# Down products: two passes over three prompt tiles each, or one pass over four with two more tiles from fetched rows

## The chip, the cores and the metric

The kernel runs on one core of a Trainium2 chip. The metric is the device time of one launch in microseconds (us); lower is better. Of the kernel before there are three timed runs and one profiled execution.

## What is computed

A one-layer decoder step for a prompt of 1024 tokens (8 tiles of 128) and 8 sample tokens, width 1024. The mixer (mLSTM and retention) is untouched. The change lies in the PEER channel mixer behind it: each token picks, for each of 8 heads, 16 of 16384 experts by product keys, and sums their rows of `peer_v`, weighted by a softmax gate times the GELU of the token's product with the expert's row of `peer_u`.

```python
e_idx = jnp.take_along_axis(cand_i, top_pos, axis=-1)      # 8 heads x 16 experts per token
gate = jax.nn.softmax(top_s, axis=-1)
a = jax.nn.gelu(jnp.einsum('thkd,td->thk', u_tab[eb], xb), approximate=False)
out = jnp.einsum('thk,thkd->td', (gb * a), v_tab[eb])
x = x + out;  y = rmsnorm(x, rms_final_g)
```

## The kernel before

The experts form 128 blocks of 128. Prompt tiles 0 to 5 (768 tokens) are "dense": for each block TensorE computes the products of all 768 tokens with all 128 experts of the block, in three fp32r terms (`u_unit`, two halves of 384 columns, 48 matmuls a block), ScalarE takes the GELU into `av` and SyncE stores it to `a_dram` (`act_scratch`, 128 blocks x 128 experts x 768 tokens). Tiles 6 and 7 and the samples are "rows": Pool fetches one expert row per token and pick with an indirect DMA (128 rows of 4 KB, one per partition), 264 of them, and VectorE takes the dot product. There are 128 picks a token, so 128 fetches a tile.

The stages after the mixer, each a `nc.Block` with its engines' programs written out in order:

- top-k: scores and selection on VectorE beside blocks 0 to 21 on TensorE (`E_TOPK`);
- decode (10 blocks, `E_DECODE`): picks become expert numbers. `ORDER` lists the tiles; for the first `PET` = 7 of them TensorE sums and transposes the one-hot parts (L1534, L1538), for the last two VectorE folds them instead (L1610) and keeps `e_tok` and `gate_tok` by token;
- gates: `NSUB` = 12 chunks of 64 tokens. Two fp16 one-hot factors built on VectorE are multiplied on TensorE (L1662, 128 matmuls a chunk) into dense gates, stored to `g_dram` (`gate_scratch`); two u blocks ride along with each chunk;
- rows (blocks 56 to 127): `row_idx` is built from `e_tok` (L1843), Pool gathers rows of `peer_u` (L1750), eight for every two blocks, into an 8-slot ring, VectorE takes the dots. Near the end GELU and gates give `row_weight`, TensorE finishes the samples, and the first `NV1` = 8 rows of `peer_v` are fetched and added into `yt` (L1859);
- down (`down_phase`), the stage that is rewritten.

In the down stage a "pair" is two blocks. SyncE loads into one of four slots the pair's rows of `peer_v` (1 MB), and for three tiles (384 tokens) its activations and gates (`Pair.load`). VectorE multiplies them (`wf`, two instructions, L2070), ScalarE and VectorE split `peer_v` and `wf` into high and low fp32r parts (`v_hi` L2020, `w_hi` L2022, `v_lo` L2075 twice, `w_lo` L2079). TensorE does 36 matmuls of 512 columns (2 blocks x 3 tiles x 3 terms x 2 halves of the width; L1992, L1994, L1997) into six PSUM banks. 64 pairs for tiles 0 to 2 are followed by 64 for tiles 3 to 5, so `peer_v` is read twice. Between pairs VectorE adds two fetched rows into `yt` for tiles 6 and 7 (`add`, L2088), 248 in all; each add waits on the one before. Pool fetches them (L1946) into an 8-slot ring `y_ring`: fetch n waits until add n-8 is done (`add_done`). ScalarE's `v_hi` of pair n waits until TensorE has finished pair n-2 (`mm_done`), and VectorE, whose instructions run in program order, waits for its inputs in that order: `wf`, `v_lo`, `w_lo`, then the adds. Each tile ends with evacuation onto `x2`, a square sum, a root and a scaling (L2106 to L2122), then its store.

Of the kernel before, what the change touches and what calls it, by code (L numbers as in the profile page):

```python
# [12 lines left out]
U32 = mybir.dt.uint32  # L13
# [7 lines left out]
P = 128  # L21
D = 1024
# [88 lines left out]
class Pair:  # L111
# [9 lines left out]
    def load(self, sp, A, a_dram, g_dram, g, j):  # L121

        N = TL * P
        SG = N // SUB
        sp.dma_start(self.v[:, :, :], A["peer_v"][bass.ds(j * 2 * P, 2 * P), :].rearrange("(e p) d -> p e d", p=P)
                     ).then_inc(self.v_in, 16)
        sp.dma_start(self.a[:, :, :], a_dram[bass.ds(2 * j, 2), :, g * N:(g + 1) * N].rearrange("e p t -> p e t")
                     ).then_inc(self.a_in, 16)
        sp.dma_start(self.g[:, :, :, :], g_dram[j, :, g * SG:(g + 1) * SG]).then_inc(self.g_in, 16)


def build(nc, A, O):
    with ExitStack() as top:
# [42 lines left out]
        with ExitStack() as up:  # L176
# [1029 lines left out]
def up_phase(nc, A, own, sb, ps, sem, ident, hn, x2_dram, hs_dram, g_dram, a_dram, ys, yt, idx, wt, av, late, picks_dram, first_query, old):  # L1206
# [58 lines left out]
    with ExitStack() as both:  # L1265
# [8 lines left out]
        with ExitStack() as st, nc.Block() as block:  # L1274
# [219 lines left out]
        with ExitStack() as st, nc.Block() as block:  # L1494
# [11 lines left out]
            left = late[:, 6 * NT * K8:6 * NT * K8 + DENSE]  # L1506
            e3T = sb(st, "e3T", [P, 3, DENSE + NS])
# [4 lines left out]
            ORDER = [*range(TG), NC, *range(TG, NC)]  # L1512
            PET = TG + 1
# [55 lines left out]
            def _(dve):  # L1569
# [19 lines left out]
                for i, t in enumerate(ORDER):  # L1589
                    b, r = i % 2, rows(t)  # L1590
                    if i >= 2:
                        dve.wait_ge(t_done, i - 1)
# [14 lines left out]
                    if i >= PET:  # L1607
# [4 lines left out]
                        v.tensor_tensor(e_tok[:, t - TG], oh[:, b, 0], oh[:, b, 1], ALU.add)  # L1612
                        v.tensor_copy(gate_tok[:, (t - TG) * NK:(t - TG + 1) * NK], gt[:, t, :])
# [3 lines left out]
                ch.mark(v.tensor_copy(e3s[:, :, :], e3T[:, :, DENSE:DENSE + NS]))  # L1617
# [110 lines left out]
    with ExitStack() as st, nc.Block() as block:  # L1728
# [48 lines left out]
        def _(sp):  # L1777
# [13 lines left out]
            for s in range(2):  # L1791
                Pair(sem, s, late[:, s * SLOT:(s + 1) * SLOT]).load(sp, A, a_dram, g_dram, 0, s)
# [461 lines left out]
```

## Time and profile before

| | us |
|---|---|
| timed runs: median of 3 (lowest to highest) | 3260.46 (3257.35 to 3261.04) |
| profiled execution, span | 3256.3 |
| TensorE busy | 3153.1 (97%) |
| VectorE busy | 2404.6 (74%) |
| ScalarE busy | 994.9 (31%) |
| Pool busy | 745.5 (23%) |
| moved by DMA | 754.30 MB |

A busy figure is the time in which the engine has an instruction running; the issuing of DMAs on SyncE and ScalarE is not in it, Pool's indirect DMAs are. By the starts of their first instructions, the gate stage runs from 1265 to 1566 us, the rows stage to 2193 us, the down stage to the end at 3256.3 us. The page's division of the span by engine is an average over stages with different limits.

### The profile page before, as it was taken

How to read it: one execution, taken by the hardware profiler on the slowest of the kernel's cores; microseconds unless marked ns; L12 is line 12 of the kernel's file. 1: busy time of each engine (PE TensorE's matmuls, PEld its weight loads, DVE VectorE, ACT ScalarE, POOL GpSimd, SP SyncE). 2: the span in 40 equal slices, each digit the busy share in tenths (PEclk: the TensorE clock that was granted, in tenths of full speed). 3: DMA queues.
4: the chain of work that ended last, by engine and by line, in shares of the span. 5: the costliest groups of instructions: out<-in, count | busy, mean ns of one | idle time of the engine just before them, and what ended most of it. 6: DMA issues, size and time to landing. Idle time of an engine off the chain costs nothing. (4 is left out here: it accounts for less than half of the span.)

```text
span 3256.3 us, 49375 instructions
## 1 busy us (share of the span) xinstructions
PE 3153.1 (97%) x17258; PEld 2783.8 (85%) x17258; DVE 2404.6 (74%) x5108; ACT 994.9 (31%) x1487; POOL 745.5 (23%) x565
## 2 busy tenths in 40 slices
PE   7999999799999999999999999989999999999998
PEld 5777777578999899999999999977888888888887
DVE  5666555445999867999577777747888888888886
ACT  4323333222222123444222222223333334333333
POOL 0000000000000000000376656634333333433330
PEclk8999999899999999999999999999999999999999
DMA  4111110222221122877999999979999999999993
GB/s 163 40 44 58 58 41 27 92 91 96 72 72 53 64 91 86 254 248 240 330 416 376 367 360 360 360 286 404 376 353 352 354 350 394 385 352 356 355 351 139
DMA packets 324580, 754.30 MB, mean 232 GB/s; under 512 B 22456, under 2 KB 154044, under 8 KB 323312
## 3 DMA queue, kind: packets, MB, share of 16 engines
q1 hardware_dynamic: 145024, 408.29, 34.2%
q0 software_dynamic: 79776, 290.00, 23.5%
q10 hardware_dynamic: 99664, 54.56, 5.7%
q8 instruction: 60, 0.98, 0.1%
q14 instruction: 56, 0.46, 0.0%
HBM read 637.82 MB, written 114.95 MB: 231 GB/s over the span
## 5 line engine op out<-in xcount | busy, mean ns | idle before, releaser
L1251 PE MATMUL u_p<-hn_hi,u_hi 128*128 128x384 f32 x2048 | 701.4, 342 | 13.8 <-DVE u_lo L1240 8.0
L1252 PE MATMUL u_p<-hn_lo,u_hi 128*128 128x384 f32 x2048 | 694.5, 339 | 0.0
L1253 PE MATMUL u_p<-hn_hi,u_lo 128*128 128x384 f32 x2048 | 694.2, 339 | 0.0
L1750 POOL DMA_INDIRECT s_ring<-in_peer_u,row_idx x264 | 335.3, 1270 | 1168.2 <-DVE row_idx L1843 962.9
L1946 POOL DMA_INDIRECT y_ring<-in_peer_v,row_idx x248 | 369.1, 1488 | 621.8 <-DVE yt L2088 571.6
L1992 PE MATMUL y_p<-v_hi,w_hi 128*128 128x512 f32 x1536 | 474.5, 390 | 10.5 <-DVE w_lo L2079 10.5
L1997 PE MATMUL y_p<-v_hi,w_lo 128*128 128x512 f32 x1536 | 473.8, 390 | 0.0
L1994 PE MATMUL y_p<-v_lo,w_hi 128*128 128x512 f32 x1536 | 473.7, 390 | 0.0
L1251 PEld LDWEIGHTS u_p<-hn_hi,u_hi 128*128 128x128 f32 x2048 | 387.2, 189 | 16.1 <-DVE u_lo L1240 8.9
L1253 PEld LDWEIGHTS u_p<-hn_hi,u_lo 128*128 128x128 f32 x2048 | 387.6, 189 | 0.0
L1252 PEld LDWEIGHTS u_p<-hn_lo,u_hi 128*128 128x128 f32 x2048 | 387.5, 189 | 0.0
L1260 ACT ACTIVATE act_tile<-u_p 128x384 f32<-128x384 f32 x256 | 125.8, 491 | 838.1 <-PE u_p L1253 838.1
L1992 PEld LDWEIGHTS y_p<-v_hi,w_hi 128*128 128x128 f32 x1536 | 288.8, 188 | 71.4 <-DVE v_lo L2075 8.6
L1851 DVE CUSTOM_DVE_ANT_0 s_junk<-s_ring,s_hr 128x1024 f32<-128x1024 f32 x256 | 313.4, 1224 | 39.0 <-DMA s_ring<-in_peer_u,row_idx 12.3
L1994 PEld LDWEIGHTS y_p<-v_lo,w_hi 128*128 128x128 f32 x1536 | 289.1, 188 | 60.2
L1997 PEld LDWEIGHTS y_p<-v_hi,w_lo 128*128 128x128 f32 x1536 | 288.9, 188 | 60.1
L2088 DVE SCALAR_TENSOR_TENSOR yt<-y_ring,row_weight,yt 128x1024 f32<-128x1024 f32 x248 | 317.8, 1282 | 24.2 <-DMA y_ring<-in_peer_v,row_idx 7.0
L1240 DVE TENSOR_TENSOR u_lo<-u_raw,u_hi 128x1024 fp32r<-128x1024 f32 x128 | 156.3, 1221 | 189.6 <-ACT u_hi L1236 189.6
L411 PE MATMUL pp<-late_r,xn_hi 128*128 128x512 f32 x512 | 221.8, 433 | 17.7 <-DMA ident<-in_ident 12.6
L2020 ACT ACTIVATE v_hi<-late 128x1024 fp32r<-128x1024 f32 x128 | 129.1, 1056 | 336.7 <-PE y_p L1997 333.4
L2020 ACT ACTIVATE v_hi<-down_raw 128x1024 fp32r<-128x1024 f32 x128 | 128.6, 1052 | 327.4 <-PE y_p L1997 327.4
L2075 DVE TENSOR_TENSOR v_lo<-down_raw,v_hi 128x1024 fp32r<-128x1024 f32 x128 | 151.0, 1221 | 85.2 <-ACT v_hi L2020 85.2
(349 smaller groups left out, 4651.5 us busy)
## 6 DMA issues: line engine op xcount, KB each, us to landing
u_raw<-in_peer_ut SPq DMA_DIRECT2D x128, 512.0 KB, 7.7
late<-in_peer_v SPq DMA_DIRECT2D x64, 1024.0 KB, 7.0
down_raw<-in_peer_v SPq DMA_DIRECT2D x64, 1024.0 KB, 7.1
act_scratch<-act_tile SPq DMA_DIRECT2D x128, 384.0 KB, 5.1
gate_scratch<-gbuf ACTq DMA_DIRECT2D x6, 4096.0 KB, 16.4
gate_scratch<-late ACTq DMA_DIRECT2D x6, 4096.0 KB, 20.9
late<-act_scratch SPq DMA_DIRECT2D x64, 384.0 KB, 7.5
late<-gate_scratch SPq DMA_DIRECT2D x64, 384.0 KB, 9.1
```

The lines of the kernel that those rows point to most:

```text
L411: mm(dst, xh[:, k, tok], wh[:, k, :], start=(k == 0), stop=False)
L1251: mm(b, uh[:, s, k, :], hn_hi[:, k, t], start=(k == 0), stop=False)
L1252: mm(b, uh[:, s, k, :], hn_lo[:, k, t], start=False, stop=False)
L1253: last = mm(b, ul[:, s, k, :], hn_hi[:, k, t], start=False, stop=(k == ND - 1))
L1750: nc.gpsimd.indirect_dma_start(out=ring[:, s, :], out_offset=None, in_=src, in_offset=bass.IndirectOffsetOnAxis(ap=idx[:, column:column + ...
L1851: v.tensor_tensor_reduce(junk[:, :], ring[:, n % RING, :], h, 1.0, 0.0, ALU.mult, ALU.add, dots[:, n:n + 1]).then_inc(dot_done, 1)
L1946: nc.gpsimd.indirect_dma_start(out=ring[:, n % RING, :], out_offset=None, in_=A["peer_v"], in_offset=bass.IndirectOffsetOnAxis(ap=idx[:, N ...
L1992: mm(py[t][i][:, :], wh[:, s, e, tok], vh[:, s, e, i * 512:(i + 1) * 512], start=a, stop=False)
L1994: mm(py[t][i][:, :], wh[:, s, e, tok], vl[:, s, e, i * 512:(i + 1) * 512], start=False, stop=False)
L1997: done = mm(py[t][i][:, :], wl[:, s, e, tok], vh[:, s, e, i * 512:(i + 1) * 512], start=False, stop=z)
L2020: ac(vh[:, s, e, :], slot[r].v[:, e, :], ACT.Copy).then_inc(vhi_done, 1)
L2088: v.scalar_tensor_tensor(yt[:, t, :], ring[:, n, :], wt[:, bass.ds(column, 1)], yt[:, t, :], ALU.mult, ALU.add).then_inc(add_done, 1)
```

## The change

Only tiles 0 to 3 go through the down products, in one pass of 64 pairs: 512 tokens a pair, 48 matmuls into all eight PSUM banks. Tiles 4 and 5 keep their dense up products (the `u_unit` halves stay 384 columns), but their down sums are made from fetched rows like those of tiles 6 and 7. Their activations are picked out of `a_dram` one value per token and pick: for each of 256 columns Pool issues an indirect DMA of 128 single floats (`pick`), whose index is expert x 768 + token. Their gates stay by token in `gate_tok`, for which the decode stage folds four tiles on VectorE and transposes five on TensorE. The gate stage has 8 chunks for 12, so the rows stage takes over eight u blocks and starts at block 48. `NV1` is 40: 40 of the row adds are done in the rows stage, 472 in the down stage. There VectorE does eight adds behind each of the pairs 1 to 59, and none behind pairs 60 to 63. Pool issues, from its eighth fetch on, seven picks for every eight fetches until the 256 picks are out. The five row tiles are normalised during the last four pairs, the four product tiles one by one at the end. The final load of `y_late` and the constant `tok` are new.

The diff, cut to its core:

```diff
 NU = NG + NS
-NV1 = 8
-TL = TG // 2
+NV1 = 40
+TV = 4
+VD = TV * P
+GV = NC - TV
+NG2 = GV * P - NG
+TL = TV
 CH = DENSE // 2
-NSUB = DENSE // SUB
+NSUB = VD // SUB
...
         N = TL * P
-        SG = N // SUB
         sp.dma_start(self.v[:, :, :], A["peer_v"][bass.ds(j * 2 * P, 2 * P), :].rearrange("(e p) d -> p e d", p=P)
                      ).then_inc(self.v_in, 16)
-        sp.dma_start(self.a[:, :, :], a_dram[bass.ds(2 * j, 2), :, g * N:(g + 1) * N].rearrange("e p t -> p e t")
+        sp.dma_start(self.a[:, :, :], a_dram[bass.ds(2 * j, 2), :, 0:N].rearrange("e p t -> p e t")
                      ).then_inc(self.a_in, 16)
-        sp.dma_start(self.g[:, :, :, :], g_dram[j, :, g * SG:(g + 1) * SG]).then_inc(self.g_in, 16)
+        sp.dma_start(self.g[:, :, :, :], g_dram[j]).then_inc(self.g_in, 16)
...
-            ORDER = [*range(TG), NC, *range(TG, NC)]
-            PET = TG + 1
+            ORDER = [*range(TV), NC, *range(TG, NC), *range(TV, TG)]
+            PET = TV + 1
...
-                    if i >= 2:
+                    if 2 <= i < PET + 2:
...
+                        q = i - PET
+                        v.tensor_tensor(e_tok[:, q], oh[:, b, 0], oh[:, b, 1], ALU.add)
+                        v.tensor_copy(gate_tok[:, q * NK:(q + 1) * NK], gt[:, t, :])
...
-            for t in range(GT):
-                v.scalar_tensor_tensor(idx_f[:, t * NK:(t + 1) * NK], e_tok[:, t, 0, :], float(NK), e_tok[:, t, 1, :],
+            for t in range(GV):
...
+            dve.wait_ge(idxf_done, GV + 1)
+            v.tensor_copy(idx[:, 0:NU], idx_f[:, 0:NU]).then_inc(idx_done, 1)
+            for q in range(GV - GT):
+                at = NU + q * NK
+                v.tensor_scalar(idx_f[:, NG2 + at:NG2 + at + NK], idx_f[:, at:at + NK], float(DENSE), tok[:, q:q + 1],
+                                ALU.mult, ALU.add).then_inc(idxf_done, 1)
+            dve.wait_ge(idxf_done, 2 * GV - GT + 1)
+            v.tensor_copy(idx[:, NU:], idx_f[:, NU:]).then_inc(idx_done, 1)
...
+    NADD = NG + NG2 - NV1
+    QADD = (NADD // RING + 1) // SLOTS
+    PER = 7
...
+        FIRST = [NC, *range(TG, NC), *range(TV, TG)]
...
+            acts = a_dram.rearrange("e p (t o) -> (e p t) o", o=1)
+
+            def pick(c):
+                nc.gpsimd.indirect_dma_start(
+                    out=picked[:, c:c + 1], out_offset=None, in_=acts,
+                    in_offset=bass.IndirectOffsetOnAxis(ap=idx[:, NU + NG2 + c:NU + NG2 + c + 1], axis=0)
+                ).then_inc(act_in[c // SUB], 16)
+
             pool.wait_ge(vhi_done, 1)
-            for n in range(NG - NV1):
+            for n in range(NADD):
                 if n >= RING:
                     pool.wait_ge(add_done, n - RING + 1)
+                c = NV1 + n if NV1 + n < NG else NU + NV1 + n - NG
                 nc.gpsimd.indirect_dma_start(
                     out=ring[:, n % RING, :], out_offset=None, in_=A["peer_v"],
-                    in_offset=bass.IndirectOffsetOnAxis(ap=idx[:, NV1 + n:NV1 + n + 1], axis=0)
-                ).then_inc(row_in[n % RING], 16)
+                    in_offset=bass.IndirectOffsetOnAxis(ap=idx[:, c:c + 1], axis=0)).then_inc(row_in[n % RING], 16)
+                if n == RING - 1:
+                    for p in range(2):
+                        pool.wait_ge(a_out[p], 16 * (NK // 2))
+                if n >= RING - 1:
+                    for c in range((n - RING + 1) * PER // RING, (n - RING + 2) * PER // RING):
+                        if c < NG2:
+                            pick(c)
...
+            with sp.Fori(1, 3) as q:
                 for s in range(SLOTS):
-                    reload(sp, 0, SLOTS * q + s, s)
-            for g in range(2):
-                sp.dma_start(y[:, g], x2_dram[g * N:(g + 1) * N, :].rearrange("(t p) d -> p t d", p=P)).then_inc(x_in, 16)
+                    reload(sp, SLOTS * q + s, s)
+            sp.dma_start(y[:, :, :], x2_dram[0:N, :].rearrange("(t p) d -> p t d", p=P)).then_inc(x_in, 16)
+            sp.dma_start(y2[:, :, :], x2_dram[N:DENSE, :].rearrange("(t p) d -> p t d", p=P)).then_inc(x2_in, 16)
...
+            pair(0, 0, first=True)
+            with pe.Fori(0, NP // 2 - 1) as i:
+                pair(2 * i + 1, 1)
+                pair(2 * i + 2, 0)
+            pair(NP - 1, 1, last=True)
...
+            q = NQ - 1
+            pair(SLOTS * q, 0, q)
+            act.wait_ge(add_done, NADD)
+            for n, t in enumerate(FIRST):
+                square(t, n)
...
+            for t in range(TL):
+                act.wait_ge(ev_done, 2 * t + 2)
+                square(t, len(FIRST) + t)
+                act.wait_ge(ms_done, t + 2)
+                ac(rstd[:, t:t + 1], ss[:, t:t + 1], ACT.Sqrt).then_inc(root_done, 1)
...
+            def adds(q, r, t):
+
+                for k in range(RING):
+                    dve.wait_ge(row_in[k], 16 * SLOTS * q + 16 * r)
+                    done = RING * SLOTS * q + RING * (r - 1) + k
+                    if not (isinstance(q, int) and done == 0):
+                        dve.wait_ge(add_done, done)
+                    column = RING * SLOTS * q + RING * (r - 1) + k + NV1
+                    into = row_of(FIRST[t + 1])
+                    v.scalar_tensor_tensor(into, ring[:, k, :], wt[:, bass.ds(column, 1)], into, ALU.mult,
+                                           ALU.add).then_inc(add_done, 1)
...
+            def weights(t):
+                c = slice((t - GT) * NK, (t - GT + 1) * NK)
+                dve.wait_ge(x2_in, 16)
+                for i in range(c.start // SUB, c.stop // SUB):
+                    dve.wait_ge(act_in[i], 16 * SUB)
+                w = slice(t * NK, (t + 1) * NK)
+                v.tensor_tensor(wt[:, w], picked[:, c], gate_tok[:, w], ALU.mult).then_inc(wt_done, 1)
+                dve.wait_ge(wt_done, t - GT + 1)
...
+            for t in range(GV):
+                if t >= GT:
+                    weights(t)
+                if t == 0:
+                    four(0, 0, fresh=True)
+                with dve.Fori(QT[t - 1] if t else 1, QT[t]) as q:
+                    four(q, t)
+            q = NQ - 1
+            pair(SLOTS * q, 0, q)
+            pair(SLOTS * q + 1, 1, q)
+            mean(slice(TL, NT), len(FIRST))
+            pair(SLOTS * q + 2, 2, q)
+            inverse(slice(TL, NT), 1)
+            pair(SLOTS * q + 3, 3, q)
+            for t in FIRST:
+                scale(t, 1)
             for t in range(TL):
+                evacuate(t)
+                mean(slice(t, t + 1), len(FIRST) + t + 1)
+                inverse(slice(t, t + 1), t + 2)
+                scale(t, t + 2)
```

## Rows read from the trace of the kernel before

**Rows 1.** Stretches: engine busy us (instructions), then TensorE's granted clock, DMA share, GB/s
```profile
1600.00:1700.00 100.00, 100.00 (x572) 100.00 (x571) 73.42 (x109) 23.93 (x36) 63.84 (x51) 1.00 1.00 396
...
2300.00:2500.00 200.00, 200.00 (x884) 165.58 (x884) 162.28 (x172) 68.67 (x75) 71.46 (x50) 1.00 0.95 357
```
**Rows 2.** Waits of the down stage, 2190 to 3256 us: total, times, longest
```profile
POOL y_ring L1946 <- DVE yt L2088: 571.6, 119, 10.1
```
**Rows 3.** VectorE, groups by shape over the whole span: busy us, mean ns, idle before
```profile
L2079 DVE TENSOR_TENSOR w_lo<-wf,w_hi 128x768 fp32r<-128x768 f32 x128 | 121.8, 952 | 0.0
L2070 DVE TENSOR_TENSOR wf<-late 128x384 f32<-128x384 f32 x128 | 65.3, 552 | 0.1
```
**Rows 4.** VectorE in order of time, one full cycle of a pair: start, us
```profile
2213.51 1.02 DVE L2070 TENSOR_TENSOR wf<-down_raw 128x384 f32<-128x384 f32 x2
2214.45 2.36 DVE L2075 TENSOR_TENSOR v_lo<-down_raw,v_hi 128x1024 fp32r<-128x1024 f32 x2
2216.72 0.95 DVE L2079 TENSOR_TENSOR w_lo<-wf,w_hi 128x768 fp32r<-128x768 f32 x1
2217.59 2.67 DVE L2088 SCALAR_TENSOR_TENSOR yt<-y_ring,row_weight,yt 128x1024 f32<-128x1024 f32 x2
2220.18 1.02 DVE L2070 TENSOR_TENSOR wf<-down_raw 128x384 f32<-128x384 f32 x2
```
**Rows 5.** Pool in order of time: start, us, [idle before, releaser]
```profile
1574.31 0.94 POOL L1750 DMA_INDIRECT s_ring<-in_peer_u,row_idx  x1 [0.31 <-issue]
...
1632.51 1.08 POOL L1750 DMA_INDIRECT s_ring<-in_peer_u,row_idx  x1 [0.31 <-issue]
...
1670.60 1.43 POOL L1750 DMA_INDIRECT s_ring<-in_peer_u,row_idx  x1 [0.30 <-issue]
...
2194.41 1.80 POOL L1946 DMA_INDIRECT y_ring<-in_peer_v,row_idx  x1 [9.97 <-ACT v_hi L2020]
...
2212.48 1.93 POOL L1946 DMA_INDIRECT y_ring<-in_peer_v,row_idx  x1 [0.65 <-DVE yt L2088]
```
**Rows 6.** Ten microseconds inside that Pool run, columns as in rows 1
```profile
1650.00:1660.00 10.00, 10.00 (x59) 10.00 (x58) 8.49 (x13) 2.05 (x3) 8.02 (x7) 1.00 1.03 420
```
**Rows 7.** VectorE and Pool at the same moment of the down stage
```profile
2741.32 2.67 DVE L2088 SCALAR_TENSOR_TENSOR yt<-y_ring,row_weight,yt 128x1024 f32<-128x1024 f32 x2
2743.91 1.02 DVE L2070 TENSOR_TENSOR wf<-down_raw 128x384 f32<-128x384 f32 x2
...
2742.87 1.94 POOL L1946 DMA_INDIRECT y_ring<-in_peer_v,row_idx  x1 [4.81 <-DVE yt L2088]
```
**Rows 8.** A stretch with backlog in the DMA queues, and one after idle TensorE
```profile
2280.00:2290.00 10.00, 10.00 (x46) 8.29 (x45) 8.49 (x10) 2.74 (x3) 2.91 (x2) 1.00 1.03 404
...
2195.00:2200.00 5.00, 2.45 (x6) 2.02 (x7) 2.40 (x3) 2.71 (x4) 4.08 (x4) 0.50 1.03 408
```
**Rows 9.** DMA queues over the span: packets, MB, share of 16 engines; one issue group's landing
```profile
q0 software_dynamic: 79776, 290.00, 23.5%
q10 hardware_dynamic: 99664, 54.56, 5.7%
...
y_ring<-in_peer_v,row_idx POOLq DMA_INDIRECT x248, 7.6
```
**Rows 10.** TensorE groups: the gate stage, 1272 to 1560 us, then the decode stage
```profile
L1251 PE MATMUL u_p<-hn_hi,u_hi 128*128 128x384 f32 x376 | 131.0, 348 | 0.0
...
L1662 PE MATMUL g_p<-one 128*128 128x128 f16 x1499 | 94.9, 219 | 0.0
...
L1534 PE MATMUL d_t<-d_ident,d_oh 128*128 128x128 bf16 (+1 forms) x224 | 12.7, 211 | 0.0
```
**Rows 11.** VectorE folding one tile in the decode stage
```profile
1243.43 2.41 DVE L1610 TENSOR_TENSOR d_oh<-d_oh 128x2048 bf16<-128x2048 bf16 x3
```
**Rows 12.** The end, VectorE in order of time
```profile
3242.89 1.29 DVE L2106 TENSOR_TENSOR y_rows<-y_p,y_rows 128x512 f32<-128x512 f32 x2 [5.11 <-PE y_p L1997]
...
3251.99 1.28 DVE L2122 SCALAR_TENSOR_TENSOR y_rows<-y_rows,y_rstd,g_final 128x1024 f32<-128x1024 f32 x1
```

More of the change, by code:

```diff
@@ L1901, in down_phase @@
     NQ = NP // SLOTS
-    QA = (NG - NV1) // RING
-    QT = (NK - NV1) // RING
+    NADD = NG + NG2 - NV1
+    QADD = (NADD // RING + 1) // SLOTS
+    QT = [((t + 1) * NK - NV1) // RING // SLOTS + 1 for t in range(GV)]
+    assert NADD == RING * (SLOTS * QADD - 1) and QT[-1] == QADD == NQ - 1
+    assert all(((t + 1) * NK - NV1) // RING == SLOTS * QT[t] - 1 for t in range(GV))
+    PER = 7
     with ExitStack() as st, nc.Block() as block:
@@ L1922, in down_phase @@
-        FINISH = [[*range(TL), TL, TL + 1], [TL, *range(TL)]]
-        def row_of(g, i):
-            if i < TL:
-                return y[:, g, i, :]
-            return ys[:, :] if i > TL else yt[:, g, :]
-        def out_rows(g, i):
-            t = TL * g + i if i < TL else NC if i > TL else TG + g
-            return slice(t * P, t * P + rows(t))
-        def reload(sp, g, j, s):
-            n = NP * g + j
+        act_in = [sem(f"y_act_in{i}") for i in range(NG2 // SUB)]
+        x_in, x2_in, gf_in, ones_set, wf_done, whi_done, wlo_done, vhi_done, vlo_done, mm_done, tile_done, ev_done, sq_done, ms_done, \
+            root_done, rstd_done, y_done, y_out, add_done, wt_done = (
+                sem("y_" + n) for n in ("x_in", "x2_in", "gf_in", "ones", "wf", "whi", "wlo", "vhi", "vlo", "mm", "tile", "ev", "sq",
+                                        "ms", "root", "rstd", "done", "out", "add", "wt"))
@@ L1978, in _, with pair @@
             mm = nc.tensor.matmul
-            def pair(g, j, s, first=False, last=False):
-                n = NP * g + j
+            def pair(n, s, first=False, last=False):
                 pe.wait_ge(vlo_done, 2 * n + 2)
@@ L1986, in pair @@
                 for e, t in by_tile if last else by_expert:
-                    if first and e == 0 and g:
-                        pe.wait_ge(ev_done, 2 * t + 2)
                     tok = slice(t * P, (t + 1) * P)
@@ L1998, in pair @@
                                   start=False, stop=z)
-                    if z and t < TL - 1:
+                    if z:
                         done.then_inc(tile_done, 1)
-                done.then_inc(mm_done, 1)
-            for g in range(2):
-                pair(g, 0, 0, first=True)
-                with pe.Fori(0, NP // 2 - 1) as i:
-                    pair(g, 2 * i + 1, 1)
-                    pair(g, 2 * i + 2, 0)
-                pair(g, NP - 1, 1, last=True)
+                if not last:
+                    done.then_inc(mm_done, 1)
+            pair(0, 0, first=True)
[3 more added lines that the diff above has]
+            pair(NP - 1, 1, last=True)
         @block.scalar
@@ L2093, in four @@
                     pair(SLOTS * q + r, r, q, fresh)
-                    if t is not None:
-                        add(q, r, t)
-            def evacuate(g, t):
-                if t == 0:
-                    dve.wait_ge(x_in, 32)
-                if t < TL - 1:
-                    dve.wait_ge(tile_done, (TL - 1) * g + t + 1)
-                else:
-                    dve.wait_ge(mm_done, NP * (g + 1))
+                    if not (fresh and r == 0):
+                        adds(q, r, t)
+            def weights(t):
[6 more added lines that the diff above has]
+                dve.wait_ge(wt_done, t - GT + 1)
```

184 lines of the change are left out of this document (62 added, 122 removed).

## Prediction

> **What bounds the kernel now.** I read the stretches first, then the waits, then each engine in order of time. In the rows stage and in the down stage TensorE is busy without a break at its higher clock, 2.4 GHz (granted 1.00) [rows 1]: 572 matmuls of 384 columns in 100 us are 0.175 us each, 884 of 512 columns in 200 us are 0.226 us each. A pair is 36 x 0.226 = 8.1 us, and 128 pairs are 1042 us of the 1063 us from the start of the down stage (2193.0) to the end. The others wait: Pool stands idle for 571.6 us until an add frees a slot [rows 2]. VectorE is the next: a pair's work and two adds take from 2213.51 to 2220.18, 6.67 us of the 8.1 [rows 4]. DMA is third: between 8.1 us pairs the queues moved 357 GB/s, and 404 to 420 while there was a backlog [rows 1, 6, 8]. So the question is what a third less TensorE work uncovers.
>
> **The sum.** The profiled execution's span is 3256.3 us; the median of the timed runs is 3260.46, 4.2 more, which I carry over.
>
> TensorE, down stage: 64 x 48 matmuls for 128 x 36. A pair takes 48 x 0.226 = 10.9 us, 64 of them 695 us: 347 us leave TensorE.
>
> VectorE, down stage: starts of instructions give 0.94 for two `wf`, 2.27 for two `v_lo`, 0.87 for `w_lo` [rows 4]. `wf` grows from 384 to 512 columns and `w_lo` from 768 to 1024; 384 more columns cost 952 - 552 = 400 ns [rows 3], so 128 more cost 0.13 (twice) and 256 more 0.27: 1.21 + 2.27 + 1.14 = 4.6 us. Adds wait for one another. The pair of adds occupies 2.59 us, two instructions of 1.28 that together last 2.67, so they start 1.39 apart [rows 4]; eight take 7 x 1.39 + 1.20 = 10.9. A pair with adds is 15.5 us of VectorE, more than TensorE's 10.9. TensorE is no longer the bound: it would idle 4.7 us a pair.
>
> DMA, down stage, per pair: 1.05 MB of `peer_v`, 0.52 of activations, 0.52 of gates, eight fetches of 0.52: 6.29 MB, which at 404 GB/s [rows 8] is 15.6 us. That is level with VectorE; I take 15.6 for pairs with eight fetches and no picks.
> The Trainium skill (DMA: Bandwidth & Descriptors, Specifications) puts HBM at about 358 GB/s per core. By that the pair would be 17.6 us and the 22 pairs below 44 us longer. The backlog rows stand above it, so I don't use it.
>
> Pool, down stage: this is what the change loads most. An indirect DMA costs Pool 0.94 us plus 0.30 between two when VectorE is idle, 1.24 in all; beside a busy VectorE it takes longer [rows 5]. The reason stands in [rows 7]: a fetch starts at 2742.87 inside the second add, which ends at 2743.99, and finishes 0.82 after that; it waited for the running VectorE instruction to end. VectorE itself is not held: it goes on at 2743.91, again 2.59 after its first add. From 1632.51 to 1670.60 Pool issued 23 fetches and one plain DMA without waiting for anyone, beside a VectorE busy 0.85: 38.1 us, 1.6 each [rows 5, 6]. The first ten fetches of the down stage, 2194.41 to 2212.48, took 1.81 each [rows 5].
> The new program wants 300 fetches (minus the seven before the first pick, 293 with picks between) and 256 picks before picks end: 549 Pool DMAs counted from the eighth fetch, some 37 pairs' worth, 15 per pair. No row shows a pick of single floats. Its 128 indices and 128 descriptors are as many as a fetch's, so I give it a fetch's Pool time. Bounds of one: 1.24 (VectorE never in the way) and 1.81. At 1.6 beside 0.85 busy and 1.24 beside none, a VectorE busy 15.5 of some 22 us (0.7) gives 1.54; as only every second DMA is followed by an add I take 1.5. Then 15 x 1.5 = 22.5 us a pair, above VectorE's 15.5, DMA's 15.6 and TensorE's 10.9: **Pool sets the pace while picks last**, 549 x 1.5 = 824 us (681 to 994).
> After that 472 - 296 = 176 adds remain, 22 pairs at 15.6 = 343 us. Pool is no bound there: one fetch per add of 1.39, rows land 7.6 us after issue [rows 9], and 4.6 us of pair work plus seven adds (14.3 us) lie before the last slot's row is needed.
>
> The tail: pairs 60 to 63 have no adds. `w_lo` of pair 60 comes 4.6 us behind the last add; three pairs on TensorE are 32.6; the first tile of pair 63 is ready 2.7 into it. ScalarE's five squares and VectorE's five scalings (1.28 each [rows 12]) lie beside TensorE. The four tiles are then finished one after the other: three took 3.0 each up to the start of the last scaling [rows 12], where a scaling overlapped the next tile's square; now they don't overlap, so 3.0 + 1.3 = 4.3 each, 17.2, and 3.0 from the last scaling's end to the end as now. 4.6 + 32.6 + 2.7 + 17.2 + 3.0 = 60 us.
>
> The down stage, first fetch 1.4 us in as now: 1.4 + 824 + 343 + 60 = 1228, for 1063: **+165 us**. (The first seven fetches come before the count; at 1.5 they are 11 us, which the first adds would need anyway, and the last adds' lag behind the picks is counted in the 176. I leave them out; they belong to the upper side.)
>
> Earlier stages. Gates: in 288 us stood 3 x 376 u matmuls at 0.175 and 1499 of the gates [rows 10], so a gate matmul is (288 - 197) / 1499 = 0.06 us. Four chunks of 128 fall away: -31 us. Their eight u blocks only move, at the same TensorE price, and VectorE and DMA are under TensorE there (4 fetches a block as now [rows 1]). Decode: two tiles' transposes leave TensorE (12.7 / 7 = 1.8 each [rows 10]), two more folds of 2.41 come to VectorE [rows 11], which the u blocks wait for through `u_lo`: between -4 and +4, I take 0. The 32 adds moved into the rows stage make VectorE 2 x 1.14 + 8 x 1.39 = 13.4 of the 16.8 us of two blocks: hidden; if not, at most 4 x 8 x 1.39 = 44. SyncE issues 64 x 3 loads for 128 x 3 and waits, as now, for slots three pairs ahead: nothing. Index arithmetic, `weights` (a wait for picks issued some 60 fetches before) and `y_late`: nothing seen, a few us.
>
> Sum: 3256.3 + 165 - 31 = 3390, plus 4.2: **3394 us, 4% slower**.
>
> **Rivals.** *Picks are cheap for Pool, VectorE and DMA bound.* For: Pool's time may go with bytes, and no row has a four-byte pick. Against: the descriptors are as many. It decides when a pick costs Pool under (15.6 - 8 x 1.24) / 7 = 0.8 us. Then the first adds start 10 us in as now, 59 groups at 15.6 end at 926, plus 60: 986 us, -77 - 31: 3152 us. This is the side on which the change is faster.
> *Pool at its floor.* If a waiting VectorE is hardly ever in the way, 549 x 1.24 = 681: 143 less, 3251 us; up to 1.37 a DMA it is 3322.
> *Small packets fill the DMA engines, or Pool is at 1.8.* 256 picks are 2048 packets per engine. q0's packets took 0.235 x 16 x 3256 / 79776 = 0.154 us, q10's 0.030 [rows 9]. At 0.030 they are 61 us; at 0.154, 314. The bytes of the 37 pairs, 230 MB, need 572: 886 for 824, 3456 us. Pool at 1.81 gives 3394 + 170 = 3564.
> *TensorE falls to 1.2 GHz in its pauses.* After 8 us without matmuls the granted clock was 0.50 [rows 8]. A whole pair at that is 21.7 us, still under 22.5; in the 22 later pairs it could cost up to 6.1 each, 134, but there the pause is 4.7 us and a busy TensorE got its clock back; I expect under 20. It is part of the upper side.
> *VectorE held by Pool.* A mechanism of its own: if every Pool DMA stopped VectorE for 0.94 us, a pair would be 15.5 + 15 x 0.94 = 29.6 us, 37 pairs 1095, and the 22 later ones 7.5 longer each: 3394 + 271 + 165 = 3830 us. [rows 7] speak against it. The Trainium skill (SBUF — State Buffer, SBUF: two separate sides) calls the port pair that both share an exclusive lock, held by whoever starts first for the whole instruction; [rows 7] agree for Pool's side and not for VectorE's.
> *The change doesn't do what it says* (the pass isn't limited by fetches because picks run late and `weights` stalls): picks 0 to 127 are issued by fetch 153 and wanted at 216; unlikely.
>
> **How the numbers follow.** The forecast (1.37 to 1.65 a Pool DMA, 3322 to 3476) gets 0.50; cheap picks 0.12; Pool's floor, 3251 to 3322, 0.13; packets, clock or slow Pool, 3476 to 3564, 0.20; VectorE held 0.03; doesn't do it 0.02. The range 3250 to 3500 holds the forecast, the floor and the near part of the slow cases. A measurement here can tell 0.2% (6.5 us) from no change. Faster: 0.12 and a little of the floor, 0.15; within 0.2%: 0.04; slower: 0.81.
>
> **What would show it.** In the first 37 pairs: Pool without idle time but the 0.30 between DMAs, 15 of them in 22 us; VectorE waiting for `y_ring` rows; TensorE waiting for `w_lo`, 11 us a pair. Later: adds 1.39 apart, DMA at 404 GB/s. Gate stage 31 us shorter. It is wrong if picks take Pool well under 0.9 us, or if VectorE never waits for rows.

## The result, and the profile after

| | before | after |
|---|---|---|
| timed runs, median (lowest to highest), us | 3258.93 (3257.35 to 3261.04) | 3384.0 (3379.42 to 3389.05) |
| profiled execution, span, us | 3256.3 | 3377.6 |
| TensorE / VectorE / Pool busy, us | 3153.1 / 2404.6 / 745.5 | 2887.9 / 2429.0 / 1264.1 |

The ratio is 1.039 (95% interval 1.0369 to 1.041): the kernel became 3.9% slower, 3384 us where 3394 was forecast. (The median before is of four runs here.) TensorE lost 265 us of work and Pool gained 519. The stretches, columns as in [rows 1], the first while picks are issued, the second after them:

```profile
2300.00:2400.00 100.00, 55.70 (x201) 43.63 (x200) 69.61 (x62) 14.76 (x15) 79.58 (x68) 0.79 0.87 308
3100.00:3200.00 100.00, 81.05 (x301) 63.96 (x300) 93.46 (x82) 17.83 (x18) 62.88 (x51) 0.87 1.01 393
```

TensorE, without a pause in [rows 1], is busy 56 and 81 us of 100. In the first stretch Pool issues 68 DMAs in 100 us, 1.47 each, busy 79.6; the other 20.4 us are the 0.30 between two of them. In the second VectorE is busy 93.5, and DMA has its backlog. The waits of the down stage (total, times, longest):

```profile
PE y_p L2016 <- DVE w_lo L2099: 393.3, 60, 13.7
DVE yt L2110 <- DMA y_ring<-in_peer_v,row_idx: 171.1, 86, 5.2
POOL y_ring L1972 <- issue: 133.8, 439, 0.3
POOL y_ring L1972 <- DVE y_late L2110: 82.6, 25, 4.7
POOL picked_act L1962 <- issue: 78.1, 256, 0.3
DVE y_late L2110 <- DMA y_ring<-in_peer_v,row_idx: 66.2, 27, 5.7
```

[rows 2] had Pool waiting 571.6 us for adds. Now 82.6 are left, all but 0.6 of them after the last pick. VectorE waits for fetched rows 237 us, TensorE for VectorE's `w_lo` 393. A stretch of Pool and the same moment on VectorE (start, us):

```profile
2416.81 1.85 POOL L1962 DMA_INDIRECT picked_act<-act_scratch,row_idx  x1 [0.30 <-issue]
2418.96 0.93 POOL L1972 DMA_INDIRECT y_ring<-in_peer_v,row_idx  x1 [0.30 <-issue]
2420.20 1.98 POOL L1962 DMA_INDIRECT picked_act<-act_scratch,row_idx  x1 [0.30 <-issue]
2422.48 0.94 POOL L1972 DMA_INDIRECT y_ring<-in_peer_v,row_idx  x1 [0.31 <-issue]
2423.73 0.94 POOL L1962 DMA_INDIRECT picked_act<-act_scratch,row_idx  x1 [0.30 <-issue]
...
2416.55 1.28 DVE L2110 SCALAR_TENSOR_TENSOR yt<-y_ring,row_weight,yt 128x1024 f32<-128x1024 f32 x1 [0.86 <-DMA y_ring<-in_peer_v,row_idx]
2417.75 1.29 DVE L2090 TENSOR_TENSOR wf<-late 128x512 f32<-128x512 f32 x2
2418.96 2.40 DVE L2095 TENSOR_TENSOR v_lo<-late,v_hi 128x1024 fp32r<-128x1024 f32 x2
```

A pick of 128 floats costs Pool what a fetch of 128 rows costs: 0.94 where nothing is in the way, both here and there. The pick at 2416.81 waits for the add that ends at 2417.83 and is done 0.83 later; the one at 2420.20 waits for the second `v_lo`, which ends at 2421.36, and is done 0.82 later. This holds throughout: of the 547 Pool DMAs from the first pick to the last, 272 took more than 1 us, and every one of these ended 0.82 us (within 0.04) behind the end of a VectorE instruction; for 197 of them that was one behind which VectorE paused.

The later pairs, VectorE in order of time:

```profile
3030.71 1.29 DVE L2090 TENSOR_TENSOR wf<-down_raw 128x512 f32<-128x512 f32 x2
3031.92 2.39 DVE L2095 TENSOR_TENSOR v_lo<-down_raw,v_hi 128x1024 fp32r<-128x1024 f32 x2
3034.23 1.21 DVE L2099 TENSOR_TENSOR w_lo<-wf,w_hi 128x1024 fp32r<-128x1024 f32 x1
3035.36 11.28 DVE L2110 SCALAR_TENSOR_TENSOR y_late<-y_ring,row_weight,y_late 128x1024 f32<-128x1024 f32 x8
3046.56 1.29 DVE L2090 TENSOR_TENSOR wf<-down_raw 128x512 f32<-128x512 f32 x2
```

A pair is 15.85 us of VectorE without a gap: 4.65 for the products and 11.2 for eight adds, which start 1.43 apart, for 1.39 in the forecast. That isn't Pool's doing. The last eight adds run when Pool has issued its last fetch (over at 3302.98) and take as long; in the kernel before, 107 of the 124 pairs of adds are 1.42 or 1.43 apart too, here with Pool idle since 3175.36:

```profile
3302.04 0.94 POOL L1972 DMA_INDIRECT y_ring<-in_peer_v,row_idx  x1 [0.30 <-issue]
3305.49 11.29 DVE L2110 SCALAR_TENSOR_TENSOR y_late<-y_ring,row_weight,y_late 128x1024 f32<-128x1024 f32 x8
...
3178.70 2.71 DVE L2088 SCALAR_TENSOR_TENSOR yt<-y_ring,row_weight,yt 128x1024 f32<-128x1024 f32 x2
```

(the last line is of the kernel before; the pair in [rows 4] took 2.67.)

### The profile page after: what moved, and what is told of

It is laid out like the page before. It is cut to its first block and busy times, and to the rows that moved or that the text cites. A ratio compares the mean times of both kernels' runs of the same rounds, so it can differ in the third digit from the quotient of the medians.

```text
span 3377.6 us, 43979 instructions
## 1 busy us (share of the span) xinstructions
PE 2887.9 (86%) x15144; PEld 2533.8 (75%) x15144; DVE 2429.0 (72%) x4929; ACT 799.9 (24%) x1229; POOL 1264.1 (37%) x1077
## 5 line engine op out<-in xcount | busy, mean ns | idle before, releaser
L2016 PE MATMUL y_p<-v_hi,w_hi 128*128 128x512 f32 x1024 | 369.9, 446 | 393.3 <-DVE w_lo L2099 393.3
L1972 POOL DMA_INDIRECT y_ring<-in_peer_v,row_idx x472 | 544.2, 1153 | 236.4 <-issue 133.8
L2016 PEld LDWEIGHTS y_p<-v_hi,w_hi 128*128 128x128 f32 x1024 | 216.6, 218 | 462.3 <-DVE w_lo L2099 411.9
L2110 DVE SCALAR_TENSOR_TENSOR y_late<-y_ring,row_weight,y_late 128x1024 f32<-128x1024 f32 x256 | 329.0, 1285 | 95.0 <-DMA y_ring<-in_peer_v,row_idx 66.2
L2018 PE MATMUL y_p<-v_lo,w_hi 128*128 128x512 f32 x1024 | 352.6, 429 | 0.0
L2021 PE MATMUL y_p<-v_hi,w_lo 128*128 128x512 f32 x1024 | 347.9, 424 | 0.0
L1962 POOL DMA_INDIRECT picked_act<-act_scratch,row_idx x256 | 308.4, 1205 | 78.1 <-issue 78.1
L2046 ACT ACTIVATE w_hi<-wf 128x1024 fp32r<-128x1024 f32 x64 | 67.6, 1057 | 973.4 <-DVE wf L2090 973.4
L2018 PEld LDWEIGHTS y_p<-v_lo,w_hi 128*128 128x128 f32 x1024 | 218.4, 213 | 51.7
L2021 PEld LDWEIGHTS y_p<-v_hi,w_lo 128*128 128x128 f32 x1024 | 215.0, 210 | 50.0
L415 PE MATMUL pp<-late_r,xn_hi 128*128 128x512 f32 x512 | 220.4, 431 | 16.5 <-DMA ident<-in_ident 12.1
```

The lines of the kernel that those rows point to most:

```text
L415: mm(dst, xh[:, k, tok], wh[:, k, :], start=(k == 0), stop=False)
L1962: nc.gpsimd.indirect_dma_start(out=picked[:, c:c + 1], out_offset=None, in_=acts, in_offset=bass.IndirectOffsetOnAxis(ap=idx[:, NU + NG2 + ...
L1972: nc.gpsimd.indirect_dma_start(out=ring[:, n % RING, :], out_offset=None, in_=A["peer_v"], in_offset=bass.IndirectOffsetOnAxis(ap=idx[:, c ...
L2016: mm(py[t][i][:, :], wh[:, s, e, tok], vh[:, s, e, i * 512:(i + 1) * 512], start=a, stop=False)
L2018: mm(py[t][i][:, :], wh[:, s, e, tok], vl[:, s, e, i * 512:(i + 1) * 512], start=False, stop=False)
L2021: done = mm(py[t][i][:, :], wl[:, s, e, tok], vh[:, s, e, i * 512:(i + 1) * 512], start=False, stop=z)
```

## The experiments

The theory: in the first 37 pairs Pool's serial list of indirect DMAs is the bound, and in the later 22 VectorE with DMA close below. The rivals: each pick has a fixed price wherever it lies; TensorE's clock; DMA. Every kernel but one is the changed kernel with one edit; the diffs are cut to their core. Stretch A is from the first pick to the last, by Pool's starts; stretch B from the last pick to the start of the last add. All are from the profiled executions; the number of Pool DMAs in A follows from the order in `pick`, and "us each" is A over that number, the 0.30 and any waiting included.

| edit | ratio to before (95%) | A, us | Pool DMAs, us each | VectorE busy in A | B, us |
|---|---|---|---|---|---|
| none | 1.039 (1.0369-1.041) | 797.8 | 547, 1.46 | 0.69 | 349 |
| no picks | 0.9754 (0.9728-0.9779) | | | | |
| half the picks | 0.9892 (0.9864-0.992) | 639.6 | 418, 1.53 | 0.84 | 352 |
| 14 picks per 8 fetches | 1.0543 (1.0517-1.057) | 559.4 | 402, 1.39 | 0.50 | 638 |
| 6 picks per 8 fetches | 1.0397 (1.0369-1.0424) | 879.1 | 596, 1.48 | 0.72 | 257 |
| no TensorE term `v_lo` | 1.0325 (1.0305-1.0345) | 792.0 | 547, 1.45 | 0.69 | 347 |
| adds of 128 columns | 1.0164 (1.0144-1.0184) | 734.7 | 547, 1.34 | 0.37 | 336 |
| half of `v_lo` | 1.0258 (1.0233-1.0283) | 770.5 | 547, 1.41 | 0.67 | 337 |
| an eighth of the activations | 1.0359 (1.0334-1.0383) | 794.9 | 547, 1.45 | 0.69 | 346 |
| both of these | 1.0191 (1.0167-1.0215) | 755.6 | 547, 1.38 | 0.68 | 324 |
| `v_lo` in two instructions | 1.0308 (1.0286-1.033) | 765.5 | 547, 1.40 | 0.73 | 353 |
| adds in two instructions | 1.0617 (1.0581-1.0654) | 815.9 | 547, 1.49 | 0.70 | 417 |

**Without the picks.**

```diff
                 if n >= RING - 1:
                     for c in range((n - RING + 1) * PER // RING, (n - RING + 2) * PER // RING):
-                        if c < NG2:
-                            pick(c)
+                        pass
...
```

> The changed kernel without its 256 picks: the picked activations are filled with ones by VectorE, so the sums of tiles 4 and 5 are left wrong in that factor; fetches, adds and products stay. Theory (Pool's count of indirect DMAs sets the pace of the first 37 pairs, 15 of them at 1.46 us against 15.85 us of VectorE): with 8 fetches a pair Pool needs 11.7 us, so all 59 groups of adds run at the late pace of 15.85 us. The down stage is then 12 + 59 x 15.85 + 61 = 1008 us for 1225: the time falls by 217 us to about 3167, 0.972 of the kernel before. Rival (the pace of the first 37 pairs is that of fetched rows in HBM, of low TensorE clock, or of anything else that isn't the picks): the time stays within 60 us of 3384.

3182.4 us, 202 less, where 217 were expected and the rival allowed 60. The 256 picks cost about 200 us, more than the whole slowdown. The rest of the change, alone, is 2.5% faster than the kernel before, but it leaves out a factor of two tiles and so isn't a kernel to use. The time is 15 us above the forecast because the groups of adds came 16.2 us apart on average (first 2166.56, 59th 3107.76): most are 15.85 apart, but the first three gaps between groups are 22.7, 19.6 and 18.5 us and two near 2300 are 18.6. VectorE's waits for fetched rows, 23.7 us in all, lie there, while the DMA queues had a backlog (408 GB/s). That DMA held these groups is read from the trace; no run tests it:

```profile
2200.00:2300.00 100.00, 77.17 (x290) 60.86 (x289) 88.92 (x78) 17.83 (x18) 57.32 (x48) 0.88 1.03 408
2700.00:2800.00 100.00, 77.46 (x303) 61.59 (x302) 93.22 (x83) 17.83 (x18) 61.59 (x52) 0.90 1.01 395
```

**Half the picks, and picks twice as dense.** Two edits that part Pool's count from a fixed price.

```diff
-                        if c < NG2:
+                        if c < NG2 and c % 2 == 0:
...
```

> The changed kernel with every second pick left out (128 of 256; the others' factor is one, so tiles 4 and 5 are left wrong there), placed as before among the fetches. Theory (Pool's queue is serial and is the bound only while its sum is above VectorE's): 293 fetches + 128 picks at 1.46 us are 615 us for 802, just above the 586 us that 37 groups of adds need by themselves; so the time falls by 187 us, to about 3197. Rival (each pick costs the same extra time wherever it lies, (802 - 586) / 256 = 0.84 us, as packets in the DMA engines or as a hold on VectorE would): half of the 217 us, to about 3276.

```diff
-    PER = 7
+    PER = 14
```

> The changed kernel with the picks twice as dense: fourteen for every eight fetches, so that all are issued within the first 154 fetches. Nothing is left out. Theory (Pool's count): 147 fetches + 256 picks at 1.46 us are 588 us, then 472 - 154 + 3 = 321 adds in groups of 15.85 us, 636 us, for 802 + 349: the time rises by 73 us to about 3457, as Pool's cover by VectorE's adds is used for fewer pairs. Rival (each pick has a fixed extra price of 0.84 us, wherever it lies): no change, 3384 within 10 us.

With half the picks 3225.4 us: 159 of the 202 us are gone for half the picks. A fixed price gives half, 101; the count gave 187. What was missing is in A: its DMAs came 1.53 apart, not 1.46, beside a VectorE that now waits little. Of the 0.07, 0.03 is Pool waiting for a free slot (12 us in all), which it doesn't do in the changed kernel; its DMAs proper cost 1.50. Packed twice as dense, the picks give +51 us (3434.8), where a fixed price gave none and the count +73; B is 638 us as worked out (636), and A is shorter, 1.39 a DMA beside a VectorE busy 0.50. So the picks cost what Pool's list exceeds VectorE's by, and not a price each. But Pool's price moves with what VectorE does:

```profile
2170.00:2690.00 520.00, 387.25 (x1440) 305.55 (x1439) 442.99 (x389) 89.01 (x91) 404.13 (x342) 0.87 0.99 374
...
2170.00:2690.00 520.00, 240.68 (x860) 189.61 (x858) 256.90 (x224) 51.25 (x53) 406.30 (x374) 0.72 0.68 224
```

(the same 520 us, first with half the picks, then with the dense ones: 342 Pool DMAs beside a VectorE busy 443 us, 374 beside 257.)

**TensorE a third lighter.**

```diff
-                    for i in range(2):
-                        mm(py[t][i][:, :], wh[:, s, e, tok], vl[:, s, e, i * 512:(i + 1) * 512], start=False,
-                           stop=False)
```

> The changed kernel without the TensorE term of high w by low v: 32 matmuls a pair for 48 (the sums lose that term; VectorE still computes low v). Theory (TensorE isn't on the path while adds last, whatever its clock): a pair takes it 7.2 us for 10.9, which is seen only in the last three pairs and in the first tile of the last: -3 x 3.6 - 0.9 = -12 us, to about 3372, less if low v or the loads are late there. Rival (the granted clock of 0.76 to 0.79 puts TensorE on the path: 48 x 0.226 / 0.77 = 14.1 us of a 15.85 or 22 us pair, in series with VectorE's w_lo): a third of its time leaves most pairs, 4.7 us each, more than 100 us.

3367.2 us, 17 less, where 12 were expected and the rival allowed 100 and more. In the profiles the part behind the last add is 8 us shorter, A 6 and B 2. TensorE at a granted clock of 0.79 isn't on the path of the pairs with adds.

**The picks in the kernel before.**

```diff
...
+                if n >= RING - 1:
+                    for _ in range(2 if n % 16 == 15 else 1):
+                        nc.gpsimd.indirect_dma_start(
+                            out=picked[:, at:at + 1], out_offset=None, in_=acts,
+                            in_offset=bass.IndirectOffsetOnAxis(ap=idx[:, at:at + 1], axis=0)).then_inc(act_in, 16)
+                        at += 1
...
```

> The kernel before with 256 picks of single floats added to Pool's list in its down stage, one behind each fetch from the eighth on and a second behind every sixteenth; their values are used by nobody, and nothing is left out. Theory (a pick costs only Pool's time, 1.46 us, and Pool has 571.6 us of waiting for adds there): 256 x 1.46 = 374 us fit in, TensorE stays the bound: no change within 5 us of 3259. Rival (a pick takes something from the others wherever it lies, 0.84 us each, by packets or by a hold on VectorE): up to 215 us more, less the slack of 1.4 us a pair that VectorE has, so 3259 + 40 at the least.

The ratio is 1.0005 (0.9989 to 1.0021): the same 256 picks cost nothing where Pool had time. They took more of it than expected:

```profile
L1950 POOL DMA_INDIRECT y_ring<-in_peer_v,row_idx x248 | 424.6, 1712 | 150.8 <-DVE yt L2103 93.6 <-issue 46.0 <-ACT v_hi L2035 11.2
L1959 POOL DMA_INDIRECT picked_act<-act_scratch,row_idx x256 | 344.6, 1346 | 78.1 <-issue 78.1
```

Pool's wait for adds fell from 571.6 us [rows 2] to 93.6, by 478 for 256 picks. With 0.30 between two, a DMA is 1.83 us here ((424.6 + 344.6) / 504 + 0.30), as in the start of [rows 5]; with half the picks in the changed kernel, beside a VectorE as busy (0.84 there, 0.83 here), it was 1.50.

**Narrow adds: what VectorE does to Pool's price.**

```diff
-                    v.scalar_tensor_tensor(into, ring[:, k, :], wt[:, bass.ds(column, 1)], into, ALU.mult,
+                    v.scalar_tensor_tensor(into[:, 0:P], ring[:, k, 0:P], wt[:, bass.ds(column, 1)], into[:, 0:P], ALU.mult,
```

> The changed kernel with each add of the down stage over 128 of the row's 1024 columns (the other columns of tiles 6, 7, 4 and 5 and of the samples lack those rows); fetches, picks and waits stay. Theory (a Pool DMA costs 1.24 us plus what it waits for a running VectorE instruction, so its price goes with VectorE's busy share: 1.46 at 0.69 busy in the changed kernel, 1.53 at 0.85 with half the picks, 1.39 at 0.49 with the picks twice as dense, about 1.24 + 0.32 x share): an add takes about 0.3 us for 1.4, VectorE is busy 7 us of some 20, a share of 0.34, so 1.35 a DMA: 547 x 1.35 = 738 us for 798, -60. In the 22 later pairs DMA at 404 GB/s binds, 15.6 for 15.85: -5. Together about 3319. Rival (the price above 1.24 is Pool's own, in its descriptors or in the DMA queue): 0 to -5 us, 3380.

3309.2 us. A is 63 us shorter (60 expected), at 1.34 a DMA: half of Pool's excess over 1.24 goes with the adds' width alone. B is 336 us, 15.3 a pair: with VectorE busy only half the time DMA is what is left to bind, at 408 GB/s:

```profile
3010.00:3210.00 200.00, 157.74 (x624) 125.19 (x624) 94.32 (x169) 38.64 (x40) 101.26 (x104) 0.89 1.03 408
```

**Half of low v, few activations, and both: what binds the later pairs.**

```diff
-                    v.tensor_tensor(vl[:, s, e, :], slot[r].v[:, e, :], vh[:, s, e, :].bitcast(F32),
+                    w = D if fresh else D // 2
+                    v.tensor_tensor(vl[:, s, e, 0:w], slot[r].v[:, e, 0:w], vh[:, s, e, 0:w].bitcast(F32),
```

> The changed kernel with low v computed for 512 of the 1024 columns from the fifth pair on (the other half is left as it was in the first pairs). VectorE's part of a pair falls by 2 x 0.53 = 1.07 us. Theory (VectorE binds the 22 later pairs, Pool the first 37): the later pairs 22 x 1.07 = -23 us, and a VectorE busy 0.64 for 0.69 makes a Pool DMA 0.015 us cheaper, -8 us: about 3353. Rival (DMA binds the later pairs: 6.29 MB at 404 GB/s are 15.6 us of the 15.85): -8 and -5, about 3371.

```diff
...
-            slot[s].load(sp, A, a_dram, g_dram, n)
+            slot[s].load(sp, A, a_dram, g_dram, n, SUB)
```

> The changed kernel in which, from the fifth pair on, a pair's activations are loaded for 64 of its 512 tokens (the others keep those of a pair before, so the products are left wrong). The bytes of a pair with eight fetches fall from 6.29 to 5.83 MB, 14.4 us at 404 GB/s. Theory (VectorE binds the later pairs, Pool the first): no change within 5 us of 3384. Rival (DMA binds the later pairs): VectorE can take over only where it is ready sooner, so up to 22 x 1.2 = -26 us; a rival by which DMA also slows Pool in the first pairs would show more than that.

> The changed kernel with both of the last two edits: low v for 512 of 1024 columns and activations for 64 of 512 tokens, from the fifth pair on (sums left wrong in both). Theory that VectorE alone binds the later pairs: the same as with the low v edit alone, about 3353. If VectorE and DMA stand level there (15.85 and 15.6), neither edit alone gives all of its price and both together do: 14.8 us a pair for VectorE, 14.4 for DMA, 22 x 1.07 = -23 and -8 for Pool: 3353, with the low v edit alone at 3371.

3340.6, 3376.2 and 3317.5 us. In B the first edit gave 12 us of its 23 (15.3 a pair, DMA at 408 GB/s), the second 3 of up to 26, both together 25 (14.7 a pair). VectorE binds the later pairs at 15.85 and DMA stands at 15.3 right below it. The misses lie in A: half of `v_lo` took 27 us off it where 8 were expected, the small loads alone 3, both 42. That the last is more than the sum isn't explained.

**Shorter instructions.**

```diff
-                    v.tensor_tensor(vl[:, s, e, :], slot[r].v[:, e, :], vh[:, s, e, :].bitcast(F32),
-                                    ALU.subtract).then_inc(vlo_done, 1)
+                    for i in range(2):
+                        d = slice(i * 512, (i + 1) * 512)
+                        done = v.tensor_tensor(vl[:, s, e, d], slot[r].v[:, e, d], vh[:, s, e, d].bitcast(F32),
+                                               ALU.subtract)
+                    done.then_inc(vlo_done, 1)
```

> The changed kernel with each low v of 1024 columns computed as two instructions of 512; nothing is left out. The edit that halved its work cut the first 37 pairs by 27 us, where a price of Pool's that goes with VectorE's busy share gave 8. Theory (Pool's DMA waits for the end of the instruction that VectorE is running, so its price goes with the length of the instructions): with halves of 0.55 us for 1.13 a part of those 27 us comes without less work: 10 to 20 us off the first 37 pairs, +3 us in the later 22 (two more instructions, 0.06 us each): about 3370. Rival (VectorE's work, not its instructions' length): 0 to +5 us.

```diff
...
-                    if not (isinstance(q, int) and done == 0):
-                        dve.wait_ge(add_done, done)
...
-                    v.scalar_tensor_tensor(into, ring[:, k, :], wt[:, bass.ds(column, 1)], into, ALU.mult,
-                                           ALU.add).then_inc(add_done, 1)
+                    for i in range(2):
+                        if not (isinstance(q, int) and done == 0):
+                            dve.wait_ge((half_done, add_done)[i], done)
+                        d = slice(i * 512, (i + 1) * 512)
+                        v.scalar_tensor_tensor(into[:, d], ring[:, k, d], wt[:, bass.ds(column, 1)], into[:, d],
+                                                      ALU.mult, ALU.add).then_inc((half_done, add_done)[i], 1)
```

> The changed kernel with each add of 1024 columns done as two of 512, each waiting only for the same half of the add before; nothing is left out. Two effects. The wait between dependent adds falls away: 2 x 0.6 = 1.2 to 1.25 us for 1.43, VectorE's pair 14.2 for 15.85, where DMA takes over at 15.3 (6.29 MB at 408 GB/s): the later pairs -12 us. Theory (Pool waits for the end of the running instruction, so halves of 0.6 us make its DMAs cheaper): 1.46 falls to about 1.40 in the first 37 pairs, -30 us: about 3342. Rival (VectorE's busy share sets Pool's price): a share lower by a tenth gives 0.02 us a DMA, -10 us: about 3362.

The first gave 3355.8 us: A 32 us shorter at 1.40 a DMA, with VectorE's work slightly up. So the 27 us above need no saving of work: shorter instructions alone give as much. Whether their length or their number does it isn't parted. The second was expected to be the best of the kernels that leave nothing out, and is the slowest of all, 3461.4 us. VectorE and Pool in a later pair:

```profile
3199.56 10.69 DVE L2113 SCALAR_TENSOR_TENSOR y_late<-y_ring,row_weight,y_late 128x512 f32<-128x512 f32 x16
3210.16 1.28 DVE L2091 TENSOR_TENSOR wf<-down_raw 128x512 f32<-128x512 f32 x2
3211.37 2.35 DVE L2096 TENSOR_TENSOR v_lo<-down_raw,v_hi 128x1024 fp32r<-128x1024 f32 x2
3213.64 1.21 DVE L2100 TENSOR_TENSOR w_lo<-wf,w_hi 128x1024 fp32r<-128x1024 f32 x1
3223.31 9.37 DVE L2113 SCALAR_TENSOR_TENSOR y_late<-y_ring,row_weight,y_late 128x512 f32<-128x512 f32 x14 [8.46 <-DMA y_ring<-in_peer_v,row_idx]
...
3201.24 14.43 POOL L1973 DMA_INDIRECT y_ring<-in_peer_v,row_idx  x1 [0.78 <-DVE y_late L2113]
3215.97 0.93 POOL L1973 DMA_INDIRECT y_ring<-in_peer_v,row_idx  x1 [0.30 <-issue]
```

Eight adds did fall from 11.3 to 10.7 us. But a fetch that Pool began at 3201.24, in the middle of them, ended 14.43 us later, 0.82 after the end of `w_lo` at 3214.85. In the meantime VectorE ran the rest of its 16 halves, `wf`, `v_lo` and `w_lo` without a gap, and Pool didn't get in between any two of them. Then the rows were missing, and VectorE waited 8.46 us. 36 Pool DMAs of that kernel took over 2.1 us, 274 in all; in the changed kernel none took more than 2.01. There each add waits for the one before, 0.14 to 0.16 us from end to start for nearly all, and beside a row of adds Pool goes one DMA per add.

**Six picks for eight fetches.**

```diff
-    PER = 7
+    PER = 6
```

> The changed kernel with six picks for every eight fetches for seven; nothing is left out. Theory (Pool's count): the last pick comes behind fetch 349, so 341 fetches + 256 picks are in Pool's stretch, 597 DMAs, at 14 a pair and a VectorE a little busier 1.48 us each: 884 us for 802; after it 472 - 349 + 3 = 126 adds, 250 us for 349; VectorE waits some 5 us for the last picks before the last tile's weights. Together -82 + 99 - 5 = -12 us, about 3372. Rival (a fixed price of 0.84 us a pick): no change, or 5 us more by that wait.

In the trace A is 81 us longer and B 92 shorter, as worked out. The timed ratio, 1.0397 (1.0369 to 1.0424), shows no gain: the expected 12 us are 0.35%, and these runs spread by 0.65%. It is left undecided.

## Why the prediction was right, point by point

**Pool's pace.** Forecast: 549 DMAs at 1.5, 824 us. From the eighth fetch (2165.96) to the one behind the last pick (2967.78) it was 801.8, 1.46 each. The mechanism is shown by runs and not only by the trace: without the picks, with half of them, packed denser, and in the kernel before. The cheap-picks rival fell with the durations of the picks (mean 1.205 us, fetches 1.153), and the floor of 1.24 wasn't reached, even with narrow adds (1.34). The step "VectorE's busy share sets the price" is wrong, and that its value came out close is in part luck: busy 0.84 gave 1.50 in one kernel and 0.83 gave 1.83 in another, and halving instructions moved the price both ways. At 1.83 the 549 DMAs would be 181 us more than forecast, and the time outside the range. What sets it in the changed kernel is when VectorE's current instruction ends, and beside a row of dependent adds that is once in 1.43 us.

**The first seven fetches.** The sum left them out, as covered by the first adds. They weren't: the eighth fetch starts 12.1 us behind the first, and the 801.8 are counted from there. This 12.1 hid more than half of the 22 us by which the list of DMAs was priced too high.

**VectorE and DMA later.** Forecast 15.6 a pair, from DMA level with a VectorE of 15.5; measured 15.85, and VectorE sets it. What VectorE's sum lacked is the add: 1.43 apart and not 1.39. That was a misreading: the pair in [rows 4] is one of the few short ones in the kernel before. 22 pairs: 349 for 343. DMA was mis-sized the other way, 15.3 measured for 15.6, as the backlog carried 408 GB/s and not 404.

**The tail.** From the last add's start (3315.5) to the end is 62 us, for 60 plus the add. The four tiles' scalings start 4.32 us apart, for 4.3:

```profile
3360.35 1.28 DVE L2149 SCALAR_TENSOR_TENSOR y_rows<-y_rows,y_rstd,g_final 128x1024 f32<-128x1024 f32 x1
3361.55 1.28 DVE L2134 TENSOR_TENSOR y_rows<-y_p,y_rows 128x512 f32<-128x512 f32 x2
3364.05 0.15 DVE L2138 TENSOR_SCALAR y_ss<-y_ss 128x1 f32<-128x1 f32 x1 [1.22 <-ACT y_junk L2055]
3364.47 0.16 DVE L2142 RECIPROCAL y_rstd<-y_rstd 128x1 f32<-128x1 f32 x1 [0.27 <-ACT y_rstd L2075]
3364.67 1.28 DVE L2149 SCALAR_TENSOR_TENSOR y_rows<-y_rows,y_rstd,g_final 128x1024 f32<-128x1024 f32 x1
```

The down stage, from 2152.4, took 1225 us, for 1228, but by terms that cancel: Pool's list -22, the fetches left out +12, later pairs +5, tail +2.

**Earlier stages.** The term of -31 us held for what it named: from the first gate matmul (1268.99 before, 1260.01 after) over the gate stage (-96.5) and the rows stage (+65) it is -31.6. The sum had 0 for the decode, and there the start of the gates came 9 us earlier:

```profile
1260.01 1.89 PE L1669 MATMUL g_p<-one 128*128 128x128 f16 x16 [5.39 <-DVE one L1730]
```

Some 4 of the 9 were there before the decode began. The place isn't firm to that size: the first fetch of the down stage came at 2151.3 to 2161.7 us in the twelve profiles of the changed kernel and its variants, which are the same up to there. The profiled span is 12.8 us under the forecast: 9.6 from here and 3.2 from the down stage. The medians are only 10 apart, because they lie 6.4 us above the span and not 4.2.

**The clock.** Granted 0.79 and 0.87 in the two stretches, averages between the levels of 1.2 and 2.4 GHz (0.50 and 1.00). In A TensorE was busy some 13 us a pair for the 10.9 at the higher level and idle some 8, where the forecast had 11. It costs little, as forecast: a third less TensorE work took 17 us off, 8 of them behind the last add.

**VectorE held by Pool.** Adds are 1.43 apart beside Pool's fetches and behind the last of them, so VectorE pays nothing that shows, and this rival fell. The Trainium skill (SBUF — State Buffer, SBUF: two separate sides) has the port pair as an exclusive lock, by which whoever starts first keeps the other out, for VectorE instructions with two SBUF inputs only against a GpSimd one that reads SBUF. The traces show Pool kept out by VectorE (0.82 us after its instruction's end, up to 14.43 us in all), and no run shows VectorE kept out for a DMA of Pool's.

None of the complete variants is faster than the kernel before; the best, with `v_lo` in halves, is at 1.031.

## What to carry to other kernels

Count the indirect DMAs, not their bytes: one that brings 128 floats costs Pool as much as one that brings 128 rows, and hundreds are free only while Pool would otherwise wait; here the same 256 cost nothing in one kernel and 200 us in the other. When work is taken from the engine that binds, add up each other engine's list per unit of work, with its own price beside busy neighbours. And before closing the gaps between VectorE's instructions, look for who lives in them.

## What the runs showed of the hardware

- An indirect DMA takes Pool 0.94 us and 0.30 to the next, for 4 bytes or 4 KB a partition; on average 1.34 to 1.83 in all beside a VectorE busy 0.37 to 0.84.
- A Pool DMA that meets a running VectorE instruction ends 0.82 us after the moment at which it gets in. Between dependent adds that is at the gap of some 0.14 us. In a run of VectorE instructions without a gap it was after the current one in the changed kernel (none took over 2.01 us), but in the kernel with halved adds 36 times only behind several or all of them (up to 14.43 us), and once in the kernel before with picks (4.98 us). What decides between the two wasn't found.
- The other way round no effect shows: dependent adds of 1024 columns start 1.42 to 1.43 us apart with Pool's DMAs beside them and without.
- Halving `v_lo`'s instructions made Pool's DMAs cheaper (1.40 for 1.46), halving the adds made them dearer (1.49), at busy shares of 0.73 and 0.70: the busy share doesn't set the price.
- One core moved 408 GB/s over 200 us with a DMA share of 1.03.
